# One kernel, first block's attention: head tiles interleaved with the q/k projections, dilated heads laid out by remainder, sums from a ones column

**Trace summary.** How to read it: one execution, slowest core, us unless ns; L and a number is a source line. 1 busy time by engine, 2 the same in 40 slices (tenths; PEclk the granted TensorE clock), 3 DMA queues, 4 the chain that set the end, 5 groups by cost and what they waited for, 6 DMA issues and landing times.

```text
span 4367.8 us, 49579 instructions
## 1 busy us (share of the span) xinstructions
PE 3840.5 (88%) x17197; PEld 2982.5 (68%) x17197; DVE 1824.4 (42%) x2706; ACT 1209.0 (28%) x1673; POOL 1263.9 (29%) x279
## 2 busy tenths in 40 slices
PE   5999998989997895887998899979678799898997
PEld 4788775557885653665877678858356587776886
DVE  4421424444125224664445461431456534636252
ACT  2332312333322211223333322221122333333221
POOL 2344531013543320002434134424000043422442
PEclk8999997569998985888999999989568799999998
DMA  2333320002332310001323123322000032312332
GB/s 97 96 87 105 87 87 29 0 28 80 95 94 71 107 59 1 1 1 49 106 87 116 39 87 97 96 76 89 2 1 1 16 108 89 105 59 68 97 96 67
DMA packets 384374, 292.42 MB, mean 67 GB/s; under 512 B 17737, under 2 KB 379683, under 8 KB 383688
## 3 DMA queue, kind: packets, MB, share of 16 engines
q1 hardware_dynamic: 375304, 285.67, 21.3%
...
## 4 chain that ended last, share of the span: by engine, by line
PE 75%; DVE 10%; issue 7%; POOL 4%; ACT 3%; DMA 1%; DVEq 0%; SPq 0%; ACTq 0%; POOLq 0%
PE ps L453 19%; PE ps L457 18%; PE ps L456 18%; POOL w_lo L439 4%; PE ps L903 3%; PE ps L885 3%; PE ps L892 2%; PE ps L1326 1%; DVE y_f L1871 1%; PE ps L1320 1%; PE ps L1545 1%; PE ps L1536 1%; DVE acc L492 1%; PE ps L1543 1%; PE ps L1408 1%
## 5 line engine op out<-in xcount | busy, mean ns | idle before, releaser
L439 POOL TENSOR_TENSOR w_lo<-w_raw,w_hi 128x2048 fp32r<-128x2048 f32 x274 | 1263.5, 4611 | 3054.8 <-ACT w_hi L433 3054.8
L453 PE MATMUL ps<-h_hi,w_hi 128*128 128x512 f32 x2752 | 1088.3, 395 | 80.3 <-POOL w_lo L439 32.1
L456 PE MATMUL ps<-h_lo,w_hi 128*128 128x512 f32 x2752 | 1080.4, 393 | 0.0
L457 PE MATMUL ps<-h_hi,w_lo 128*128 128x512 f32 x2752 | 1079.7, 392 | 0.0
L433 ACT ACTIVATE w_hi<-w_raw 128x2048 fp32r<-128x2048 f32 x274 | 523.4, 1910 | 747.1 <-PE ps L453 683.9
L453 PEld LDWEIGHTS ps<-h_hi,w_hi 128*128 128x128 f32 x2752 | 521.5, 190 | 201.5 <-issue 51.1
L456 PEld LDWEIGHTS ps<-h_lo,w_hi 128*128 128x128 f32 x2752 | 521.8, 190 | 112.6 <-issue 2.1
L457 PEld LDWEIGHTS ps<-h_hi,w_lo 128*128 128x128 f32 x2752 | 520.7, 189 | 112.0
L453 PE MATMUL ps<-hid_hi,w_hi 128*128 128x512 f32 x864 | 338.4, 392 | 7.5 <-POOL w_lo L439 6.9
L456 PE MATMUL ps<-hid_lo,w_hi 128*128 128x512 f32 x864 | 336.3, 389 | 0.0
L457 PE MATMUL ps<-hid_hi,w_lo 128*128 128x512 f32 x864 | 336.3, 389 | 0.0
...
## 6 DMA issues: line engine op xcount, KB each, us to landing
w_raw<-mlp_w SPq DMA_DIRECT2D x128, 512.0 KB, 4.5
...
```

What stands on the lines that cost most here:

```text
L439: pool.tensor_tensor(w_lo[:, slot], w_raw[:, slot], w_hi[:, slot].bitcast(F32), ALU.subtract)\
L453: ins = pe.matmul(o, whi[:, kw, cols], rhi(kr), start=a == 0, stop=False)
L456: pe.matmul(o, whi[:, kw, cols], rlo(kr), start=False, stop=False)
L457: ins = pe.matmul(o, wlo[:, kw, cols], rhi(kr), start=False, stop=a == n - 1)
```

**Timings so far.**

- time, median of 3 runs: 4382.73 us (4376.33 to 4385.43)
- span of the profiled execution: 4367.8 us
- TensorE busy with matmuls: 3840.5 us, 88%
- DVE, ACT, POOL busy: 42%, 28%, 29%
- mean granted TensorE clock: 0.890
- chain that ended last: PE 75%, DVE 10%, issue 7%, POOL 4%, ACT 3%

**Reference program.**

```python
ATTN_PATTERNS = ((128, 1), (512, 4), (2048, 16))       # window, dilation
qkv = einsum('bsd,de->bse', h, w_qkv)                  # 1024 -> 3 x 1024
q = rope(q) * HEAD_DIM ** -0.5; k = rope(k)
s = where(mask, q . k, NEG_INF); m = max(s); e = exp(s - m); den = sum(e)
o = (e / den) . v;  lse = m + log(den)                 # per head and token
lses[g] = logsumexp(lse over the heads of group g) - log(n_g)
alpha = softmax(lses over the 3 groups)
merged = concat(o_g * 3 * alpha_g);  y = merged . w_out
```

**Patch.** The stages 1 to 5 become one. The v projection comes first, three of its four chunks; then follow 8 periods, one for each head tile t (two heads of 64). A period holds the 48 dense matmuls of q tile t and k tile t, cut into pieces of 6 or 12, and between the pieces stand the rotary matmuls, scores, transposes and outputs of the tile before (a = t-1), and the outputs of the tile before that. The fourth v chunk is spread over the attention of the last tile.

- A q/k chunk is now q tile t and k tile t side by side, two DMAs of 128 columns each.
- DVE multiplies the projection straight from PSUM by `cos * rstd` and `sin * rstd` (`cut`), TensorE rotates the second, DVE adds it (`rope`). It was scale, times sin, times cos, add.
- From tile 3 on, q and k are stored by remainder: 4 classes (token number mod 4) of 128 tokens. For heads 6 to 15 a score is then 4 matmuls of 128 x 128 and a head has 4 blocks; a local head has 7. Heads of dilation 16 use the same blocks with one more mask. v for those heads comes from `value_product` with a stationary operand that takes every fourth token (`class_slice`).
- Outputs: the transposed probabilities are stationary (128 columns), v moves with two columns of ones beside it, 66 columns. The sum of the row comes out of the matmul, and the row is divided after it (`keep_output`). ACT's accumulator is not used. The result is by token, and 4 transposes per tile bring it back (`by_feature_pe`).
- One head is one unit for mask, maximum, exp and copies: 16 in place of 64.
- The group weights use exp of differences of the maxima, with no Ln; a matmul with 0/1 columns (`spread`) and a mask bring the per-class sums to the natural order.

```diff
--- before.py
+++ after.py
@@ build @@
-    o_t = area_tiles("o_t", 16, DT)
-    v_tok = sbuf_at("v_tok", y_at, [TT, D])
-    masks = sbuf_at("masks", bias_at, [2 * P + 2 * S])
-    alpha_dg = sbuf_at("alpha_dg", area + 27 * 2048, [3, TT, P])
-    sm = area_tiles("sm", 27, 3)
-    ptb = area_tiles("ptb", 30, 2)
+    o_t = area_tiles("o_t", 0, DT)
+    v_aug = sbuf_at("v_aug", area + 16 * 2048, [TT, 16, VW])
+    o_tok = sbuf_at("o_tok", y_at, [TT, D])
+    turn_in = area_tiles("turn_in", 30, 2)
+    masks = sbuf_at("masks", bias_at, [N_MASKS])
+    alpha_dg = sbuf_at("alpha_dg", area + 25 * 2048, [3, TT, P])
+    sc = sbuf_at("sc", area + 25 * 2048, [2, 2 * S])
...
-    def qkv_sp():
-        with loop(sp, "sp", 6) as i:
-            for c in range(2):
-                load_cols(w_qkv, i * 512 + 256 * c, c)
...
+    def blocks(h):
+        if h >= 6:
+            return [(r, r, P * r, True, True) for r in range(CLASSES)]
+        out_ = [(0, 0, 0, True, True)]
+        for q in range(1, TT):
+            at = P if q == 1 else S + 2 * P * (q - 2)
+            out_ += [(q, q - 1, at, True, False), (q, q, at + P, False, True)]
+        return out_
+    def qkv_sp():
+        for c in range(3):
+            load_cols(w_qkv, 2 * D + 256 * c, c % 2)
+        for t in range(QK_PERIODS):
+            load((t + 1) % 2, (raw((t + 1) % 2, DT, P), w_qkv[:, P * t:P * t + P].rearrange("(k p) c -> p k c", p=P)),
+                 (raw((t + 1) % 2, DT, P, 1024), w_qkv[:, D + P * t:D + P * t + P].rearrange("(k p) c -> p k c", p=P)))
+        load_cols(w_qkv, 2 * D + 768, 1)
+    def values_pe(c, q, hm):
+        b = q + 4 * (c % 2) if c < 3 else q % 2
+        w = parts_of(c % 2, DT, 256)
+        here, apart = slice(P * q, P * q + P), class_slice(q)
+        if c == 1:
+            value_product(ps[:, b, 0:P], w, hm, here, begin=q == 0, cols=slice(0, P))
+            value_product(ps[:, b, P:2 * P], w, hm, apart, begin=False, cols=slice(P, 2 * P)).then_inc(v_done, 1)
+        else:
+            value_product(ps[:, b, 0:256], w, hm, here if c == 0 else apart, begin=q == 0,
+                          arrive=xlo_ready if (c, q) == (0, 0) else None).then_inc(v_done, 1)
+    def qk_dense_pe(t, first, last, hm):
+        for n in range(first, last):
+            part, a, term = n // 24, n % 24 // 3, n % 3
+            whi, wlo = parts_of((t + 1) % 2, DT, P, 1024 * part)
...
+    def scores_pe(h):
+        t, f = h // 2, slice(HD * (h % 2), HD * (h % 2) + HD)
+        pe.wait_ge(roped, 2 * t + 2)
+        if h < 6:
+            if h:
+                pe.wait_ge(sc_cut, score_cuts(h - 1))
+            for q in range(TT):
+                b, at = 4 + q // 2, 0 if q == 0 else P if q == 1 else 256 * (q - 2)
+                k0 = max(q - 1, 0)
+                ins = pe.matmul(ps[:, b, at:at + P * (q + 1 - k0)], qk[f, t, P * q:P * q + P],
+                                qk[f, DT + t, P * k0:P * q + P], start=True, stop=True)
+        else:
+            pe.wait_ge(sc_cut, score_cuts(5 if h < 8 else h - 2))
+            for r in range(CLASSES):
+                at = slice(P * r, P * r + P)
+                ins = pe.matmul(ps[:, 4 + h % 2, at], qk[f, t, at], qk[f, DT + t, at], start=True, stop=True)
+        ins.then_inc(sc_done, 1)
...
+    def outputs_pe(h):
+        pe.wait_ge(pt_kept, h + 1)
+        if h:
+            pe.wait_ge(av_kept, h)
+        elif h == 12:
+            pe.wait_ge(v_kept, 16)
+        for q, k, at, first, last in blocks(h):
+            ins = pe.matmul(ps[:, 3, VW * q:VW * q + VW], turned_probs(h)[:, at:at + P], v_aug[:, k, h, :], start=first, stop=last)
+        ins.then_inc(av_done, 1)
...
     def qkv_pe():
         norm_pe()
         hm = moving(h_hi, h_lo)
...
+        for c in range(3):
             pe.wait_ge(*take(w_split, "pe"))
             for q in range(TT):
-                pe.wait_ge(*take(bank_free, "pe"))
-                value_product(ps[:, q, 0:256], parts_of(c % 2, DT, 256), hm, slice(P * q, P * q + P), begin=q == 0)\
-                    .then_inc(tile_done, 1)
-
-        pe.wait_ge(*ahead(bank_free, "pe", 4))
-        with loop(pe, "pe", 4) as i:
-            for c in range(4):
-                pe.wait_ge(*take(rot_taken, "pe"))
-                pe.matmul(ps[:, c:c + 1, :], rot, qk[:, bass.ds(i * 4 + c, 1), :], start=True, stop=True)\
-                    .then_inc(rot_ready, 1)
-        end_stage("pe")
+                if c == 2:
+                    pe.wait_ge(v_kept, q + 1)
+                elif (c, q) == (1, 3):
+                    pe.wait_ge(vcol_in, 1)
+                values_pe(c, q, hm)
...
+        for t in range(QK_PERIODS):
+            a = t - 1
+            qk_dense_pe(t, 0, 6, hm)
+            if a >= 1:
+                outputs_pe(2 * a - 2)
+                turns_pe(2 * a - 1)
+            qk_dense_pe(t, 6, 12, hm)
+            if a >= 0:
+                turn_qk_pe(a, 0)
+            qk_dense_pe(t, 12, 18, hm)
+            if a >= 0:
+                turn_qk_pe(a, 1)
+            if a >= 1:
+                outputs_pe(2 * a - 1)
+            qk_dense_pe(t, 18, 30, hm)
+            if a >= 0:
+                scores_pe(2 * a)
+            qk_dense_pe(t, 30, 42, hm)
+            if a >= 0:
+                scores_pe(2 * a + 1)
+            if a >= 1:
+                by_feature_pe(a - 1)
+            qk_dense_pe(t, 42, 48, hm)
+            if a >= 0:
+                turns_pe(2 * a)
+        pe.wait_ge(*take(w_split, "pe"))
+        a = QK_PERIODS - 1
+        pe.wait_ge(qk_cut, 2 * DT)
+        turn_qk_pe(a, 0)
+        values_pe(3, 0, hm)
+        turns_pe(2 * a - 1)
+        turn_qk_pe(a, 1)
+        values_pe(3, 1, hm)
+        scores_pe(2 * a)
+        pe.wait_ge(v_kept, 13)
+        values_pe(3, 2, hm)
+        scores_pe(2 * a + 1)
+        pe.wait_ge(v_kept, 14)
+        values_pe(3, 3, hm)
+        pe.wait_ge(v_kept, 16)
+        outputs_pe(2 * a - 2)
+        turns_pe(2 * a)
+        outputs_pe(2 * a - 1)
+        turns_pe(2 * a + 1)
+        outputs_pe(2 * a)
+        by_feature_pe(a - 1)
+        outputs_pe(2 * a + 1)
+        by_feature_pe(a)
     def qkv_act():
-        for c in range(8):
+        def keep_turned(h):
+            act.wait_ge(tr_done, h + 1)
+            if h >= 2:
+                act.wait_ge(av_done, h - 1 if h < 8 else h - 2 if h < 10 else h - 3)
+            to = turned_probs(h)
+            if h < 6:
+                act.activation(to[:, 0:3 * P], ps[:, 6, 0:3 * P], ACT.Copy)
+                act.activation(to[:, S:2 * S], ps[:, 7, :], ACT.Copy).then_inc(pt_kept, 1)
+            else:
+                act.activation(to, ps[:, 6 + h % 2, :], ACT.Copy).then_inc(pt_kept, 1)
+        def exps(h):
+            act.wait_ge(mx_done, h + 1)
+            e = probs(h)
+            for q in range(TT):
+                at, n = (P * q, P) if h >= 6 else (0, P) if q == 0 else (P, 2 * P) if q == 1 else (S + 2 * P * (q - 2), 2 * P)
+                ins = act.activation(e[:, at:at + n], e[:, at:at + n], ACT.Exp, bias=maxes[:, 4 * h + q:4 * h + q + 1])
+            ins.then_inc(ex_done, 1)
...
+        for t in range(QK_PERIODS):
+            a = t - 1
+            if a >= 1:
+                keep_turned(2 * a - 2)
+            split_hi(t % 2)
+            if a >= 1:
+                keep_turned(2 * a - 1)
+            if a >= 0:
+                exps(2 * a)
+                exps(2 * a + 1)
+            if a >= 1:
+                keep_feature(a - 1)
+        a = QK_PERIODS - 1
+        keep_turned(2 * a - 2)
+        keep_values(3, 0)
+        keep_turned(2 * a - 1)
+        keep_values(3, 1)
+        exps(2 * a)
+        keep_values(3, 2)
+        exps(2 * a + 1)
+        keep_values(3, 3)
+        split_hi(0)
+        keep_turned(2 * a)
+        keep_turned(2 * a + 1)
+        keep_feature(a - 1)
+        keep_feature(a)
...
+        def cut(t, part):
+            dve.wait_ge(qk_done, 2 * t + 1 + part)
+            x_cos, x_sin, o = qk[:, DT * part + t, :], turn_in[:, part, :], ps[:, part, :]
+            if in_class(t):
+                x_cos, x_sin = by_class(x_cos), by_class(x_sin)
+                o, c_, s_ = (v.rearrange("p (i r) -> p i r", r=CLASSES) for v in (o, cos_r, sin_r))
+            else:
+                c_, s_ = cos_r, sin_r
+            dve.tensor_tensor(x_cos, o, c_, ALU.mult)
+            dve.tensor_tensor(x_sin, o, s_, ALU.mult).then_inc(qk_cut, 1)
+        def rope(t, part):
+            dve.wait_ge(rot_done, 2 * t + 1 + part)
+            dve.wait_ge(qk_cut, 2 * t + 1 + part)
+            x = qk[:, DT * part + t, :]
+            dve.tensor_tensor(x, x, ps[:, 2, :], ALU.add).then_inc(roped, 1)
...
+        def keep_output(h):
+            dve.wait_ge(av_done, h + 1)
+            o = ps[:, 3, 0:VW * TT].rearrange("p (q d) -> p q d", d=VW)
+            inv = invs[:, 4 * h:4 * h + 4]
+            link(dve.reciprocal(inv.unsqueeze(2), o[:, :, HD:HD + 1]))
```

(25 more changed lines are left out.)

388 lines of the change are left out of this document (241 added, 147 removed).

**Predicted.** TensorE was taken as the bound: projections dense at full clock, attention at half speed (0.51). The terms sum to a stretch of 267 us in place of 394.3, 127 less: 4382.7 - 127 = 4255, range 4213 to 4305.

**After the run.** The edit saved 2.4% of the run time.

The change is 109.5 us faster: medians 4270.0 us (4263.1 to 4274.6, 4 runs) and 4379.5 us before (4370.9 to 4385.4, 4 runs), ratio 0.9757, interval 0.9736 to 0.9778. The forecast was 4255 with a range of 4213 to 4305: the side and the range hold, and the point is 15 us too low. The changed stretch, from the first dense matmul to the first one of the output projection, took 287.5 us where 267 was forecast and 394.3 stood before. So the error is about 20 us inside the stretch; and the stretch accounts for 107 of the 109.5 us.

A forecast was written before the change was run, and what follows sets the result against it.

The forecast's parts named there:

- Point 1: First v product: its 8 steps come with `h_lo`, so it ends near 555.3; 4.9 us.
- Point 2: Rest of the v projection: 66 us, including 12 for weight loads stepping four tokens, taken at 0.156 in place of 0.117.
- C: Rival: clock stays at 0.50 in the whole stage; 423 us against 394, 29 slower, 4412; chance 0.03.
- Points 3 to 9: Everything after v: q/k dense 87.2, rotary 13.9, scores 28, transposes 12.7, outputs 17.2, seams 10, waits 10.6, end 16.8 us.
- Point 8: Attention periods: TensorE waits as ACT copies a head's transposes only behind the next head's exps; 10.6 us together.
- Points 3 to 7: TensorE's work in the periods: q/k dense 87.2, rotary 13.9, scores 28, transposes 12.7 and outputs 17.2, changes of form 10.
- point 5: Scores: local 13.5 us, dilated 14.4, together 28, priced at 0.63 for 256 keys and 0.36 for 128.
- point 7: Seams between matmuls of different shape, about 10 a period over 7 periods at 0.14 each: 10 us.
- The end: After the last tile: 3.6 us of exposed waits, a chain of about 10, last division, first output-projection operands; together 16.8.
- A: Rival: strided access costs more in loads, `cut` and `keep_feature`; gain 85 to 105, time 4278 to 4298; chance 0.18.
- B: Rival: clock flips in local-head periods and the end, average 0.75; gain 50 to 75, time 4308 to 4333; chance 0.09.
- D: Rival: what was to hide behind dense pieces still ends last; 20 us back, within the range; forecast with it 0.66.

The follow-up runs named there:

- full-row experiment: Kernel before, with score matmuls over all 128 rows of q and k in place of one head's 64; 4301.0 us against 4364.6 (one run).
- clock and blocks together: Kernel before, order kept, with scores over all 128 rows and dilated query tiles seeing only their own 128 keys; 4263.6 us against 4369.0, ratio 0.9745.
- The fastest version: The change with v chunk 1 256 columns wide, stepped loads from a copy by remainder, fourth v chunk by feature; 4228.9 us, ratio 0.9684.

**Why the prediction was right, and where it was off.**

**The frame held.** What was forecast to be bound by TensorE at the lower clock was: the full-row experiment shows the reading of the earlier trace rows, since only the rows that a score fills were changed and 74 us of the stage went. One half of the reason is too wide: the prediction named 64 rows (scores) or 64 columns (outputs) as the cause; the outputs still have 64 columns at clock 0.95, so it was not the columns that held it down.

**Point 1 and chunk 0** were forecast at 4.9 + 8.7 = 13.6 us and took 13.8 (549.86 to 563.64).

**Point 2 is the step that failed.** The rest of v was forecast at 66 us in all, 57 without chunk 0. It took 2.7 (one-column matmuls) + 41.6 (chunk 1) + 22.5 (chunk 2) + about 22.5 (chunk 3) = 89.3: 32 us too little was forecast. There are two errors in the sum.
- The price of a stepped load, which is the larger. DVE's factor of 1.46 was carried over to the weight load: 0.156. Measured 0.234, twice the natural 0.117 and a little over the upper bound of 0.21. The rule "take the nearest row" chose a row of another engine, and the bound "double" was the right end. Half of chunk 1 (96 loads), chunk 2 (96) and chunk 3 (96) make 288 stepped loads, and 96 x (0.234 - 0.107) + 192 x (0.234 - 0.117) is 35 us where +12 stood. (Taking the step away alone gave back 24, since at the lower clock the half in chunk 1 stays at 0.213. The text says 240 loads; the sum did price 288, as 192 x 0.039 + 4.7, so the wrong number shortened only the bound "+22".)
- The clock. No rival had it fall in the v projection alone, which I took for dense and safe; only C had v at the lower clock, with everything else. The natural half of chunk 1 was to cost 0.107 a matmul and cost 0.213: 96 x 0.106, less the 12 matmuls before the clock fell, 9 us. The last 1 us is the one-column matmuls, forecast at 1.7 and 2.7 long, since half of their loads have the step too.

**Points 3 to 9 together** were forecast at 196.4 us and took 287.5 - 13.8 - 89.3 = 184.4: 12 too many.
- Point 8 gives some 6: in place of the 10.6 us of waits for ACT's copies there are 3.9 in three waits, the longest 1.36 where 2.6 was forecast, and in the dilated periods only weight loads waited (1.2 us in all). The mechanism is right: in the local periods the outputs wait for ACT's copies, which stand behind the exps. (Its four terms add up to 6.4, not 6.6.)
- Points 3 to 7 are some 8 too dear, and 7 of these are point 5. A dilated head's 4 scores take 1.08 us to the next matmul where 1.44 was forecast, a local head's 1.71 (697.56 to 699.27) where 2.25 was. The prices 0.63 and 0.36 were read from single scores with another shape behind them, and point 7 then charged the changes of form a second time.

```profile
722.36 1.16 PE L949 MATMUL ps<-qk 64*128 64x128 f32 x8
723.44 0.50 PE L914 MATMUL ps<-h_hi,w_hi 128*128 128x512 f32 x1
```

- The end was forecast at 16.8 with 3.6 of waits in it. From the end of the last output (820.83 + 1.08 = 821.9) it took 15.4, and the waits ahead of that are 1.63 for the last k tile's `turn_in` and 0.56, 0.39, 0.38 and 0.38 at the four outputs: 18.8 in all. The waits were right; the chain was 2 longer than forecast.

So the point came within 15 us partly by luck: 32 us too few in v stand against 12 too many elsewhere. The periods show the same: 24.7, 23.2 and 23.2 us for tiles 2 to 4, where 24 to 26 was the sign of being right, and 18.6 three times for tiles 5 to 7, where it was 20 to 22.

**The rivals.** A was half right: its rule and its row were true and its result, 4278 to 4298, was not reached. The load was worse than it said (its sign was a spacing of 0.21, and it was 0.234). DVE's writes by remainder are also slower, by 1.6:

```profile
L1146 DVE TENSOR_TENSOR qk<-ps,tmp x16: 680/1084/1099, 624.1 to 771.7; 128x512 f32<-128x512 f32 x16
```

(from the kernel without the stepped load; columns are the least, median and longest ns; 680 in the natural tiles, some 1090 in the ones by remainder.) But the longer waits that A built on this, 10 to 25 us, didn't come: DVE is busy 40 of 100 us in the dilated periods, and the only wait for its `turn_in` is 1.6 us long. B and C: the clock did fall, for 44 us, in the v projection, where B had not put it. In the periods it was at 0.94 to 1.00; the dips there came in two of the three local periods, around the waits for ACT's copies (0.83 in 660 to 670, 0.72 in 709 to 715), so what B describes was there at a small size. D was the smallest: waits at half the size of point 8, not twice.

**The pages.** The step's rival rested on the Trainium skill, "SBUF — State Buffer", on its cachelines: each access that goes to a new 16-byte line pays. The trace now agrees in direction for the weight load (0.234 against 0.12) and for DVE's writes (1.08 against 0.68); no run varies the step, so that it is the 16 bytes that count isn't shown. The Trainium skill, "TensorE: Matmul & The Clock Gate", Part 1, lets the clock follow how busy TensorE is. Two runs now speak against that as the whole rule: with full rows a stage of 87% busy was granted 0.95 where 97% had 0.51, and the 128-column matmuls were kept at 0.50 at 100% busy where 256-column ones, as busy, were given back 1.00.

**Where the 107 us come from.** By the starts: clock and blocks together are worth 110 (834.5 against 944.8) in the order of before. Full rows hardly make a score cheaper by themselves: the change's local head, with 64 rows at the upper clock, takes 1.71 us for one score of 128 keys and three of 256, a change of form included, where full-array prices give 0.22 + 3 x 0.435 = 1.53. The fastest version (795.7) is another 39 ahead; that is all the rest of the change together, the new order with rotary under the projections, the ones column and a head as one unit, which no run prices one by one. The change itself stands 41.6 behind the fastest version, nearly all of it in how v is made. These two about cancel, which is why the change and the experiment without any new order end within 3 us of each other.

**Left open.** Why the clock falls around the one-column matmuls, and why 128-column matmuls leave it there while 256-column ones, as busy and with the step, get it back. The runs separate width from step, no further, and none leaves the one-column matmuls out or moves them. The kernel before has 4 of them ahead of v (8 records at 644.93), all with natural loads, and is granted 1.00 there; the change has 8 (16 records), half of them with the step. A score with full rows and right values (the other head's half of k set to zero) was not tried.
